# A depthwise convolution's sums moved from GpSimd additions to accumulating DMA transfers

### What is the reference?

```python
def causal_depthwise_conv(u, w, b):
    ch = u.shape[-1]
    y = lax.conv_general_dilated(
        u, w[:, None, :].astype(u.dtype), window_strides=(1,), padding=[(CONV_KERNEL - 1, 0)],
        dimension_numbers=("NWC", "WIO", "NWC"), feature_group_count=ch)
    return y + b

def hybrid_mixer(h, w_in, conv_w, conv_b, conv_ln_g, conv_ln_b, w_conv_out, w_att_out, w_o):
    ...
    u = u_val * jax.nn.sigmoid(u_gate)
    u = causal_depthwise_conv(u, conv_w, conv_b)
    u = jax.nn.silu(layernorm(u, conv_ln_g, conv_ln_b))
    y_conv = u @ w_conv_out
    qkv = qkv.reshape(b, s, 3, N_HEADS, HEAD_DIM)
    o = stick_breaking_attention(qkv[:, :, 0], qkv[:, :, 1], qkv[:, :, 2])
    y_att = o.reshape(b, s, ATT_WIDTH) @ w_att_out
    g_conv, g_att = jnp.split(gates, 2, axis=-1)
    merged = jax.nn.sigmoid(g_conv) * y_conv + jax.nn.sigmoid(g_att) * y_att
    return merged @ w_o
```

### Which lines change?

ScalarE's products of tiles 2 and 3 are no longer added by GpSimd's vector instructions: GpSimd issues a DMA transfer for each, from `tap_buf` to `conv`, that adds to its target. Two semaphores by turns count them, so that the transfers of one tile follow each other and those of the two tiles can overlap; product n waits until transfer n - 3 has landed. Only the taps 1 to 25 of tiles 2 and 3 go this way, 50 products where there were 60. The taps 26 to 30 of these tiles become ten multiply-adds at the end of VectorE's list, 72 where there were 62. The products come two per panel of `qk1` and `v1` (three before) and four per head (three before), with none after the heads (six before); VectorE's taps come five per head (four before), then four behind gate panel 9 and the rest behind panel 10.

```diff
--- before.py
+++ after.py
@@ -26,6 +26,7 @@
 PANEL = 1024
 WIDE = P * NB * (NB + 1) // 2
 FIRST_ADA = 16
+SUMMED = 26
 TWIN_FROM = HEADS + 2
 
 STACKED = 1
@@ -252,7 +253,8 @@
                                                          sem("yt_ready"), sem("x_ready"))
         x_even = sem("x_even")
         glu_done, glu_sig, u_ready = sem("glu_done"), sem("glu_sig"), sem("u_ready")
-        mod_one, mod_ready, pool_tap = sem("mod_one"), sem("mod_ready"), sem("pool_tap")
+        mod_one, mod_ready = sem("mod_one"), sem("mod_ready")
+        tap_sum = [sem(f"tap_sum{i}") for i in range(2)]
         tap_prod = sem("tap_prod")
         hi_of = {n: sem(f"hi_of_{n}") for n in ("qk1", "v1", "qk2", "v2", "v3", "qk3")}
         lo_of = {n: sem(f"lo_of_{n}") for n in ("qk1", "v1", "qk2", "v2", "v3", "qk3")}
@@ -373,8 +375,9 @@
 
 
         TAP_ORDER = [(c, j) for j in range(TAPS) for c in range(2)]
+        SUM_ORDER = [(c, j) for j in range(1, SUMMED) for c in range(2, CT)]
+        TAP_ORDER += [(c, j) for j in range(SUMMED, TAPS) for c in range(2, CT)]
         TAP_N = {cj: n for n, cj in enumerate(TAP_ORDER)}
-        SUM_ORDER = [(c, j) for j in range(1, TAPS) for c in range(2, CT)]
 
         block = ctx.enter_context(nc.Block())
 
@@ -484,8 +487,8 @@
             for n, (c, j) in enumerate(SUM_ORDER):
                 pool.wait_ge(tap_prod, n + 3)
                 if n >= 2:
-                    pool.wait_ge(pool_tap, n - 1)
-                nc.gpsimd.tensor_tensor(conv[:, c, :], conv[:, c, :], tap_buf[n % 3][:], ALU.add).then_inc(pool_tap, 1)
+                    pool.wait_ge(tap_sum[n % 2], 16 * (n // 2))
+                nc.gpsimd.dma_start(conv[:, c, :], tap_buf[n % 3][:], accum_op=ALU.add).then_inc(tap_sum[n % 2], 16)
 
 
             pool.wait_ge(x_again, 16)
@@ -660,7 +663,7 @@
 
                 for c, j in SUM_ORDER[tapped[0]:tapped[0] + n]:
                     if tapped[0] >= 3:
-                        act.wait_ge(pool_tap, tapped[0] - 2)
+                        act.wait_ge(tap_sum[(tapped[0] - 3) % 2], 16 * ((tapped[0] - 3) // 2 + 1))
                     nc.scalar.activation(tap_buf[tapped[0] % 3][:], u_pad[:, c, j:j + SEQ], ACT.Copy,
                                          scale=col("conv_w", c * TAPS + j)).then_inc(tap_prod, 1)
                     tapped[0] += 1
@@ -670,7 +673,7 @@
                 if i == 0:
                     first_taps()
                 qk_tile("qk1", i, QK1_BANK[i], QK[i], i % 2, qk_hi)
-                products(3)
+                products(2)
             tables(LN_EXP_TABLES)
 
             def soft(h):
@@ -720,16 +723,13 @@
                 prepare("gates", h + 1)
                 if h + 1 < HEADS:
                     gate_tile(h + 1)
-                    products(3)
+                    products(4)
                 if h + 2 < HEADS:
                     soft(h + 2)
             head_out(HEADS - 1, qk_hi, pv_done, o_hi)
-            products(4)
             gate_tile(KT)
             for i in range(KT + 1, 2 * KT):
                 prepare("gates", i)
-                if i == 9:
-                    products(len(SUM_ORDER))
                 gate_tile(i)
                 if i == 11:
                     for c in range(CT):
@@ -1166,11 +1166,14 @@
             def taps(n):
                 for c, j in TAP_ORDER[fed[0]:fed[0] + n]:
                     src = u_pad[:, c, j:j + SEQ]
+                    if c >= 2 and j == SUMMED:
+                        dve.wait_ge(tap_sum[c - 2], 16 * (SUMMED - 1))
                     if j == 0:
                         ins = nc.vector.tensor_scalar(conv[:, c, :], src, col("conv_w", c * TAPS), col("conv_b", c),
                                                       ALU.mult, ALU.add)
                     else:
-                        dve.wait_ge(tap, TAP_N[c, j - 1] + 1)
+                        if (c, j - 1) in TAP_N:
+                            dve.wait_ge(tap, TAP_N[c, j - 1] + 1)
                         ins = nc.vector.scalar_tensor_tensor(out=conv[:, c, :], in0=src,
                                                              scalar=col("conv_w", c * TAPS + j), in1=conv[:, c, :],
                                                              op0=ALU.mult, op1=ALU.add)
@@ -1279,12 +1282,12 @@
                 nc.vector.tensor_tensor(a_lo[:], sb_a[:], a_hi[:].bitcast(f32), ALU.subtract).then_inc(a_ready, 1)
                 if h:
                     head_lo(h - 1, qk_hi, qk_lo, o_hi, o_ready)
-                taps(4)
+                taps(5)
             head_lo(HEADS - 1, qk_hi, qk_lo, o_hi, o_ready)
             for i in range(KT + 1, 2 * KT):
                 feed("gates", i)
-                if i == 9:
-                    taps(len(TAP_ORDER))
+                if i <= 10:
+                    taps(4 if i == 9 else len(TAP_ORDER))
                 if i == 11:
                     dve.wait_ge(cv_mean, 1)
                     for c in range(CT):
@@ -1940,7 +1943,6 @@
                 gate(i)
                 if i == 11:
                     pe.wait_ge(tap, len(TAP_ORDER))
-                    pe.wait_ge(pool_tap, len(SUM_ORDER))
                     for k in range(CT):
                         ins = nc.tensor.matmul(ps[:, CV_MEAN, :], ones_d[:], conv[:, k, :], start=k == 0,
                                                stop=k == CT - 1)
```

### Where does the old version spend its time?

The page is one execution under the profiler, slowest core; times in us unless marked ns, Lnnn a source line. Parts: engine busy times, 40 slices in busy tenths (PEclk is TensorE's granted clock), DMA queues, the critical chain, the costliest instruction groups (busy, mean ns, idle before and its releaser), DMA issues.

```text
span 1371.4 us, 19821 instructions
## 1 busy us (share of the span) xinstructions
PE 1344.5 (98%) x7788; PEld 1170.3 (85%) x7788; DVE 986.8 (72%) x1390; ACT 714.9 (52%) x1170; POOL 180.9 (13%) x167
## 2 busy tenths in 40 slices
PE   9999999999999999999999999999999999999997
PEld 7888888788769999998887778887778999998885
DVE  6799899678587878878326764677787788776322
ACT  4466886553475555573224543557465555564221
POOL 3388343200010000004000011121000000000000
PEclk9999999999999999999999999999999999999998
DMA  9422112455701332324532144543221323333221
GB/s 368 146 92 93 47 47 77 148 183 184 299 16 62 100 117 93 122 94 155 176 100 89 62 127 121 133 112 89 95 74 34 121 93 117 100 108 108 92 92 62
DMA packets 45310, 155.98 MB, mean 114 GB/s; under 512 B 6049, under 2 KB 6305, under 8 KB 45090
## 3 DMA queue, kind: packets, MB, share of 16 engines
q1 hardware_dynamic: 42882, 149.70, 32.9%
q0 software_dynamic: 2336, 5.01, 1.6%
HBM read 143.39 MB, written 2.10 MB: 106 GB/s over the span
## 4 chain that ended last, share of the span: by engine, by line
PE 88%; DVE 7%; ACT 3%; issue 1%; POOL 0%; DVEq 0%; ACTq 0%; POOLq 0%
PE ps L1741 27%; PE ps L1742 26%; PE ps L1743 26%; PE ps L1891 1%; DVE t_buf L1098 1%; PE ps L1829 1%; DVE w_lo L1064 1%; PE ps L2157 1%; PE ps L1783 1%; PE ps L1794 1%; PE ps L1795 1%; PE ps L1799 1%; DVE h_lo L1090 1%; ACT w_hi L578 1%; PE ps L2125 0%
## 5 line engine op out<-in xcount | busy, mean ns | idle before, releaser
L1741 PE MATMUL ps<-h_hi,w_hi 128*128 128x256 f32 (+1 forms) x1120 | 374.0, 334 | 3.0 <-ACT sq L806 1.1
L1743 PE MATMUL ps<-h_hi,w_lo 128*128 128x256 f32 (+1 forms) x1120 | 371.6, 332 | 0.0
L1742 PE MATMUL ps<-h_lo,w_hi 128*128 128x256 f32 (+1 forms) x1120 | 371.4, 332 | 0.0
L1064 DVE TENSOR_TENSOR w_lo<-raw,w_hi 128x1024 fp32r<-128x1024 f32 x141 | 183.7, 1306 | 115.6 <-ACT w_hi L578 114.4
L1741 PEld LDWEIGHTS ps<-h_hi,w_hi 128*128 128x128 f32 x1120 | 212.8, 190 | 27.1 <-issue 3.5
L1743 PEld LDWEIGHTS ps<-h_hi,w_lo 128*128 128x128 f32 x1120 | 212.8, 190 | 20.3
L1742 PEld LDWEIGHTS ps<-h_lo,w_hi 128*128 128x128 f32 x1120 | 212.9, 190 | 19.4 <-issue 0.5
L578 ACT ACTIVATE w_hi<-raw 128x1024 fp32r<-128x1024 f32 x141 | 148.1, 1055 | 147.1 <-PE ps L1743 74.0
L1054 DVE TENSOR_TENSOR w_lo<-quads,w_hi 128x1024 fp32r<-128x1024 f32 (+1 forms) x152 | 164.8, 1085 | 72.7 <-ACT w_hi L578 72.7
L578 ACT ACTIVATE w_hi<-quads 128x1024 fp32r<-128x1024 f32 (+1 forms) x152 | 144.3, 949 | 78.2 <-PE ps L1743 76.6
L1741 PE MATMUL ps<-act_hi,w_hi 128*128 128x512 f32 x352 | 137.0, 389 | 0.0
(11 more groups left out here) (316 smaller groups left out, 2262.3 us busy)
## 6 DMA issues: line engine op xcount, KB each, us to landing
quads<-in_ffn_in SPq DMA_DIRECT2D x76, 512.0 KB, 4.5
raw<-in_ffn_out SPq DMA_DIRECT2D x44, 512.0 KB, 3.7
raw<-in_ada SPq DMA_DIRECT2D x32, 512.0 KB, 4.2
raw<-in_qk SPq DMA_DIRECT2D x25, 512.0 KB, 3.7
ada<-in_ada SPq DMA_DIRECT2D x16, 512.0 KB, 7.6
raw<-in_gates SPq DMA_DIRECT2D x16, 512.0 KB, 3.7
raw<-in_v SPq DMA_DIRECT2D x12, 512.0 KB, 3.7
raw<-in_ffn_in SPq DMA_DIRECT2D x12, 512.0 KB, 3.9
```

The lines of the kernel that those rows point to most:

```text
L1064: nc.vector.tensor_tensor(w_lo[SLOT[p]][:], raw[q % RAW][:], w_hi[SLOT[p]][:].bitcast(f32), ALU.subtract).then_inc(raw_used, 1)
L1741: nc.tensor.matmul(out, w[0], v[0], start=start, stop=False, **kw)
L1742: nc.tensor.matmul(out, w[0], v[1], start=False, stop=False, **kw)
L1743: return nc.tensor.matmul(out, w[1], v[0], start=False, stop=stop, **kw)
```

### How long did it take before?

| what | value |
|---|---|
| median of 3 runs | 1374.44 us (1373.54 to 1374.77) |
| the profiled execution, its time | 1373.22 us |
| its span | 1371.4 us |
| TensorE busy, of the span | 98% |
| VectorE busy | 72% |
| ScalarE busy | 52% |
| GpSimd busy | 180.9 us (13%), of which 105.7 us the 60 additions to `conv` |
| first and last start of those additions | 71.8 and 248.3 us |
| first and last start of VectorE's multiply-adds | 77.7 and 253.2 us |
| first start of the mean of `conv` on TensorE | 254.8 us |
| mean granted TensorE clock | 0.996 |

### What did the forecast say?

TensorE was taken to set the end, with ScalarE pacing the heads: 5 x 0.75 + 3.1 = 6.8 us late, less 2.1 slack, about 4.7 lost, little returned by VectorE. Forecast 1379.0 us, range 1372.8 to 1388.5.

### Did it help?

The edit cost 1.6% of the run time.

The change made the kernel slower by 1.6%: 1396.76 us (1396.18 to 1396.82, 4 runs) beside 1374.61 us (1373.54 to 1376.34, 4 runs) for the kernel before in the same comparison. The ratio is 1.0161 with a 95% interval of 1.0148 to 1.0174. The prediction was 1379.0 us with a range of 1372.8 to 1388.5. The direction, to which it gave a chance of 0.54, was right; the time lies outside the range, and the loss is 22.2 us where some 4.7 were forecast.

What follows compares the result with a forecast made beforehand.

Steps and rivals of the forecast that it cites:

- some 4.7 were forecast: Whole kernel: about 4.7 us lost, ScalarE's 6.8 us lateness before the last softplus beyond 2.1 us of slack.
- TensorE bounds the stage: Between 90 and 520 us TensorE's only wait on this stage's work is 1.7 us, before the last head's weighted sum.
- 2.36 us of idle time per head: In the heads, ScalarE is idle 2.36 us of each 12.6 us, before the gate copy.
- a fourth product costs about 0.7 us: ScalarE in the heads: three products take 1.94 us, so a fourth adds about 0.7 us.
- L - 1.4 us: ScalarE's stall per head: time from product to landing, less the 1.4 us from first product's end to fourth's back-to-back start.
- L = 3.8 us: Estimated time from product to landed 256 KB adding transfer; above 3.05 us ScalarE's idle time is used up.
- the 2.4 I had forecast: ScalarE's forecast standstill per head, 2.4 us, before the fourth product, making a head 0.75 us too long for it.
- Lateness builds up over five heads: Before the last softplus ScalarE is late by 5 x 0.75 + 3.1 = 6.8 us.
- the 2.1 us of slack: Before the last softplus: halves ready at 222.5 us, TensorE wants them at 224.6, so 2.1 us of lateness costs nothing.
- The way to the other side: Strongest faster case: landings within 3 us, idle time swallows them, TensorE's 1.7 us wait goes: 1372.8 us; faster had chance 0.09.

### Why the direction was right and the size wrong

The main cause, stated outright: the fourth product of each head's burst reuses the first one's buffer, so ScalarE stands still until the first transfer has landed, 4.22 to 5.91 us in each of seven heads, 33.0 us in all. ScalarE needs about 11.1 us of work per head and TensorE's rhythm was 12.6; with a stall of 4.5 us, the mean of the first six, a head now takes 15.6 us. The run that shows it gave the products a fourth buffer and left all else: 1372.58 us beside 1373.13 of the kernel before, the whole loss of 22 us gone.

The account closes on ScalarE. From its burst in the first head to its last `weight` it took 102.0 us (149.05 to 251.08) where it took 78.0 before (149.45 to 227.44). Seven stalls are 33.0 us and seven fourth products 4.3 (2.55 against 1.94 us per burst); idle time that ScalarE had before took up a part, six times 2.08 to 2.36 us and once 0.28, 13.6 in all: 33.0 + 4.3 - 13.6 = 23.7 of the 24.0 us.

**TensorE bounds the stage, so less contention on VectorE returns 1.7 us at most.** Right. With the fourth buffer added, TensorE still waited 1.1 us there, and the time moved by less than can be measured. VectorE was relieved all the same: between 140 and 240 us it is busy 81.0 us in that run and 90.3 in the kernel before, although it makes one tap more per head.

**ScalarE has 2.36 us of idle time per head, and a fourth product costs about 0.7 us.** The cost is right: 0.61 us by the two burst lengths. The idle time was read from one head; it alternates between 2.36 and 2.08 us and is 2.2 in the mean, which adds 0.1 us per head to the lateness.

**The fourth product waits L - 1.4 us, where L is the time from a product to its landed transfer.** Right in form. The 1.4 us are 1.2 by the measured burst (1.94 us for three products, 0.71 for one).

**L = 3.8 us.** This is the term that failed, by its size. L was about 5.9 us, the mean stall of 4.7 plus 1.2: 0.3 us until GpSimd issues, then 5.1 to 5.6 us for the first transfer of a burst, and 6.8 in the last head. I took it from GpSimd's transfers elsewhere in the kernel, 2.7 to 3.4 us in the median, and added a little for the size. What was missing is the neighbour in time. In each head VectorE's `w_lo` frees a panel buffer, SyncE loads 512 KB into it, and GpSimd's first transfer is issued 0.1 to 0.7 us behind that. With the loads of nine gate panels and one `in_ada` panel cut from 128 to 4 partitions the wait beside them was 2.38 to 2.91 us, which is near the 2.4 I had forecast; with full loads it was 4.43 us and more in the same run. So the forecast would have held for a transfer that meets no load, and that not quite by its own terms: L was 3.6 us there and the 1.4 were 1.2. The addition into the target is a lesser part: as plain copies, without the sum, the transfers still cost waits of 3.46 to 4.43 us, and the kernel took 1390.35 us. By the Trainium skill, "DMA: Bandwidth & Descriptors", section "Anatomy of one DMA", a transfer from GpSimd takes about 2.0 us plus its bytes at 436 KB per us, which makes an estimate of 2.6 us here. The plain ones that met no load landed in 2.25 to 2.29 us in the heads, and the median of all 50 was 2.5, so there the trace agrees roughly; for adding transfers in the heads it doesn't (3.3 us alone, 5.1 to 6.8 beside panel loads), and the measurement decides.

**Lateness builds up over five heads and shows less the 2.1 us of slack.** Right in form, but the sum stopped one burst early. With 4.7 us of stall its own arithmetic gives 5 x 3.0 + 5.4 - 2.1 = 18.3 us; TensorE began its products on the last softplus 17.5 us later than before (242.01 against 224.52). The seventh burst, right ahead of the last `weight`, was left out. It has a stall of 5.91 us, the longest, and the chain from there to TensorE's last head's sum ran over VectorE's `qk_lo`. TensorE's wait for it, first before, then after:

```profile
236.49 0.47 PE L1741 MATMUL ps<-a_hi,v_hi 128*128 128x512 f32 x1 [1.67 <-DVE qk_lo L1261]
```

```profile
258.68 0.76 PE L1744 MATMUL ps<-a_hi,v_hi 128*128 128x512 f32 x1 [4.07 <-DVE qk_lo L1264]
```

TensorE began that sum 22.2 us later than before.

**A second cost that the sum did not have: the clock.** When TensorE waited, its granted clock fell from 2.4 to 1.2 GHz for stretches. Four stretches of the kernel after (us, busy time of TensorE, its weight loads, VectorE, ScalarE and GpSimd, granted clock, DMA share, GB/s):

```profile
235.00:240.00 5.00, 2.34 (x11) 1.60 (x9) 2.02 (x4) 4.91 (x7) 0.84 (x1) 1.00 0.62 105
240.00:245.00 5.00, 2.99 (x10) 2.79 (x11) 4.96 (x6) 4.48 (x7) 1.38 (x2) 0.50 0.14 39
...
255.00:260.00 5.00, 1.32 (x3) 1.16 (x4) 4.78 (x6) 0.16 (x1) 0.00 (x0) 0.71 0.69 173
260.00:265.00 5.00, 5.00 (x19) 4.40 (x18) 3.72 (x6) 2.51 (x4) 0.00 (x0) 0.61 0.00 0
```

TensorE waited from 237.3 to 242.0 us and from 254.6 to 258.7 us, and the second and the fourth stretch show it at 0.50 and 0.61 of full speed. Inside the heads this costs little, since ScalarE sets the pace: from its first burst to the last `weight` it waited for the seven transfers and for nothing else that the trace shows. Behind them TensorE sets it again: from the last head's sum to the mean of `conv` it took 20.8 us (258.68 to 279.44) at a mean clock of 0.87, and 18.3 us before at 1.00. These 2.4 us go with the idle time and came back with it in the run with four buffers, which took 18.3 us for the same stretch; no run changed the clock alone. The Trainium skill, "TensorE: Matmul & The Clock Gate", section "Part 1: The HAM clock gate", says that the throttle lets half or all of the clock through and that how busy the engine is decides; the trace agrees in the 0.50 of 240 to 245 us.

22.2 us up to the last head's sum, 2.4 us up to the mean, and 1.5 us less behind it, whose cause stays open, make the 23.1 us between the spans; the timed medians differ by 22.2 us.

**The way to the other side: transfers within 3 us give 1372.8 us.** The condition never came: the fastest transfer of the changed kernel took 3.3 us from issue to landing. With the fourth buffer the kernel took 1372.58 us, but that the number is so near is luck, since the kernel before took 1373.13 us beside it, the difference is within the noise, and 1.1 us of TensorE's wait were still there.

### What carries over to other kernels?

When an in-order engine fills a ring of buffers in bursts, a burst longer than the ring turns most of the consumer's latency into a stall of the producer, once per burst (here 4.7 of 5.9 us); count the buffers against the burst before the consumer is moved to a slower path. Take the latency of a transfer from a neighbour in time as well as in kind: look in the timeline at what else is issued in the microsecond before it. And an addition moved off GpSimd pays on VectorE only where VectorE or what it releases is the limit; here TensorE was, and what VectorE gained could only pay for the ten taps it was given.

### What did the runs show of the hardware?

Beside GpSimd's additions, VectorE's operations with two inputs in SBUF take 1.4 to 2.2 times as long: in the run with the new schedule and the old additions `w_lo` took 2.30 against 1.22 us with transfers, `a_lo` up to 2.58 against 1.49, five taps 4.59 to 7.54 against 3.39. Those that read PSUM keep theirs (`qk_lo` 0.69, `sb_e` 1.62). The Trainium skill, "SBUF — State Buffer", section "Who interferes with whom", says that a VectorE instruction with two SBUF inputs contends with a GpSimd instruction that reads SBUF; the trace agrees. GpSimd's issuing of transfers did no such thing: with them the multiply-adds took 743 ns in the median, where they had taken 1122 beside the additions of the kernel before.

An adding transfer of 256 KB took 24.1 engine-microseconds and 144 packets, a plain one 10.7 and 80. Its issue kept GpSimd 0.85 us against 0.54. Where no panel load was near it, it landed in 3.3 us, with one issued 0.1 to 0.7 us ahead in 5.1 to 5.6 us, and with a second one 0.7 us behind in 6.8 us. The plain one took 2.25 to 2.29 us alone and 4.4 to 5.3 behind a load.
